# Gates on the expert's output, and a 0/1 scatter matrix in float32r instead of a gate matrix in float32

## Chip, cores and metric

One core of one Trainium2 chip. The metric is the device time of the kernel in microseconds, the median of repeated runs. One execution is taken by the hardware profiler; its times are those of the rows below.

## What is computed

The reference is a small transformer of three parts on 256 tokens of width 1024: two layers of a first kind (a dense feed-forward in the first layer, a mixture of experts in the second), and one layer of a second kind. The change lies in the mixture of experts. Each token goes to two of eight experts, and its output is the sum of theirs, weighted by its gates:

```python
top_v, top_i = lax.top_k(logits, TOP_K)                      # TOP_K = 2
top_w = jax.nn.softmax(top_v, axis=-1)
gates = jnp.sum(jax.nn.one_hot(top_i, N_EXPERTS) * top_w[..., None], axis=1)
y = jnp.zeros((B * S, D), jnp.float32)
for e in range(N_EXPERTS):                                   # 8 experts of width 3584
    y = y + gates[:, e:e + 1] * swiglu(xt, w_gate[e], w_up[e], w_down[e])
```

where `swiglu` is `(silu(x @ w_gate) * (x @ w_up)) @ w_down`, all in float32.

## The kernel before

All weights come through one stream of chunks of 128x2048 float32, 1 MB each, loaded by SyncE into six raw buffers (L291). A float32 product is made of float32r matmuls: each operand is split in a high part (rounded to float32r) and a low part (what is left), and three matmuls (L350 to L352: high by high, high by low, low by high) give the product. ScalarE makes the high part of a chunk (`hi`, L837, into `whi`), VectorE subtracts it from the raw chunk and so makes the low part (`lo`, L1158, into `wlo`). Both parts have three buffers, and `hi` of a chunk waits until TensorE has used the chunk three before it (semaphore `used`).

The expert stage (`experts`, one copy in the program of each engine) gathers up to 128 tokens of an expert into 128 slots with a 0/1 matrix (L486), and runs 14 units for each of 8 experts. A unit is 256 columns of the expert's width: two chunks of gate and up weights into PSUM bank 0, Silu on ScalarE (L928), the product `hs` on VectorE (L1295), two transposes on TensorE (`turn`, L515, into bank 1), the high part of the result on ScalarE (`hth`, L934) and the low part on VectorE (`htl`, L1301), and, one unit later, the down matmuls with a third chunk into banks 2 and 3. On TensorE a unit runs gate and up, then the down matmuls of the unit before, then `turn`.

The down matmuls of an expert's last unit run in unit j=0 of the next expert. At the end of that unit each engine's `outputs` follows: ScalarE copies bank 2 to the first half of the tile `r` (L921), VectorE copies the expert's row of the gate matrix `spread` to `spread_now` (L1286) and bank 3 to the second half of `r` (L1288). In unit j=1, TensorE waits for both (L549, L550) before its down matmuls write banks 2 and 3 again, and after `turn` it scatters (`scatter`, L533 to L539): for two tiles of tokens and two halves of the columns one float32 matmul, whose stationary operand is `spread_now` (slots by tokens, the gate where a slot holds a token, else 0) and whose moving operand is `r`. These sums stay in banks 4 to 7 over all experts; they are cleared once (`clear_sums`, L530).

The engines work in the order of their programs, with counting semaphores between them. After `outputs`, ScalarE goes on with `hi` of the next two chunks and then the Silu of unit j=1; VectorE goes on with `lo` of the same two chunks and then `hs`. After the last expert there is no further unit: evacuation, scatter and the layer norm follow one another.

Of the kernel before, what the change touches and what calls it, by code (L numbers as in the profile page):

```python
# [17 lines left out]
ALU = mybir.AluOpType  # L18
ACT = mybir.ActivationFunctionType
F32 = mybir.dt.float32  # L20
F32R = mybir.dt.float32r
I32 = mybir.dt.int32
AX = mybir.AxisListType.X

P = 128
T = 2
S = T * P
D = 1024
# [12 lines left out]
LB = 3 * UNROLL  # L41
# [15 lines left out]
D_FF, D_FFE, NE = 2816, 3584, 8  # L57
U_FF = D_FF // FU
U_E = D_FFE // FU
U_MOE = NE * U_E  # L60
# [119 lines left out]
def program(nc, stream, x_in, mem_in, pos_in, consts, route_in, cols_in, rows_in, ws_in, out):  # L180
    with ExitStack() as ctx:
        def sb(name, shape, dt=F32):
            return ctx.enter_context(nc.sbuf_tensor(name, shape, dt))
# [3 lines left out]
        def sem(name):  # L187
            if name not in sems:
                sems[name] = ctx.enter_context(nc.semaphore(name))
            return sems[name]  # L190
# [26 lines left out]
        r = sb("r", [P, T, D])  # L217
        xth = sb("xth", [P, KD, S], F32R)
        xtl = sb("xtl", [P, KD, S], F32R)
        h = sb("h", [P, T, D_IN])  # L220
        qc = sb("qc", [P, T, MLA_H, QD])
        kc = sb("kc", [P, T, MLA_H, QD])
        vc = sb("vc", [P, T, MLA_H, NOPE])
        qkt = sb("qkt", [P, 2, 512])
        prob = sb("prob", [P, 2, 512])
        probt = sb("probt", [P, 2, 512])
# [3 lines left out]
        cst = sb("cst", [P, CONST_W])  # L230
# [28 lines left out]

        onehot = hflat[:, 0:NE * S].rearrange("p (e t s) -> p e t s", e=NE, t=T)  # L260
        spread = hflat[:, NE * S:2 * NE * S].rearrange("p (e s) -> p e s", e=NE)
        spread_now = hflat[:, 2 * NE * S:2 * NE * S + S]
        route = hflat[:, 2 * NE * S + S:2 * NE * S + S + 4 * P].rearrange("p (n s) -> p n s", n=4)
        earlier, ones, slots, zeros = (route[:, n, :] for n in range(4))
        gated = r[:, :, :].rearrange("p t n -> p (t n)").rearrange("p (e t s) -> p e t s", e=NE, t=T)
# [12 lines left out]
        used = sem("used")  # L278

        def f32(ap):  # L280
            return ap.bitcast(F32)
# [65 lines left out]
        def _(pe):  # L347
# [129 lines left out]
            def experts():  # L477
# [49 lines left out]
                def clear_sums():  # L527
                    pe.wait_ge(sem("rt_spread"), 4)
                    for b in range(4, 8):
                        pe.matmul(ps[b][:, :], zeros[0:1, :], cst[0:1, 0:512], start=True, stop=False,  # L530
                                  skip_group_check=True)

                def scatter(q):  # L533

                    for t in range(T):
                        for n in range(2):
                            m = pe.matmul(ps[4 + 2 * t + n][:, :], spread_now[:, t * P:(t + 1) * P], r[:, q, n * 512:(n + 1) * 512],  # L537
                                          start=False, stop=False, skip_group_check=True)
                    m.then_inc(sem("e_sc"), 1)  # L539

                def unit(e, q, j, base, rounds, u):

                    gate_up(q, Chunk(base, rounds), Chunk(base + 1, rounds))
                    gathering = j in GATHER_AT and e is not None
                    if gathering:
                        pe.wait_ge(sem("e_ht"), u)
                        gather(e + 1, 1 - q, GATHER_AT.index(j), 1)
                    if j == 1 and not (isinstance(u, int) and u == 1):
                        pe.wait_ge(sem("e_oa"), e)  # L549
                        pe.wait_ge(sem("e_od"), e)  # L550
                    if not (isinstance(u, int) and u == 0):
                        down(Chunk(base + 2, rounds), u - 1, j == 1, j == 0)
                    if gathering:
                        pe.wait_ge(sem("e_gx"), 2 * (e + 1) + GATHER_AT.index(j) + 1)
                    turn(u)
                    if j == 1 and not (isinstance(u, int) and u == 1):
                        scatter(1 - q)

                def expert(e, q, rounds, last=False):
                    base = first_chunk - 1  # L560
# [26 lines left out]
                        expert(pair * 2 + 1 + s, 1 - s, (pair * 2 + 1 + s) * ROUNDS_E)  # L587
                expert(NE - 1, 1, (NE - 1) * ROUNDS_E, last=True)
                down(Chunk(first_chunk + 3 * U_MOE - 1), U_MOE - 1, False, True)
                pe.wait_ge(sem("e_oa"), NE)  # L590
                pe.wait_ge(sem("e_od"), NE)
                scatter(1)

            def heads(stage, work, masked):

# [227 lines left out]
        def _(act):  # L823
# [87 lines left out]
            def experts():  # L911
                first_chunk = AT["f1"]

                def gathered(q, g, n, bank):
                    act.wait_ge(sem("e_ga"), n)
                    act.activation(xth[:, 4 * g:4 * g + 4, q * P:(q + 1) * P], ps[bank][:, :].rearrange("p (k s) -> p k s", k=4),
                                   ACT.Copy).then_inc(sem("e_gh"), 1)

                def outputs(q, done):
                    act.wait_ge(*done)  # L920
                    act.activation(r[:, q, 0:512], ps[2][:, :], ACT.Copy).then_inc(sem("e_oa"), 1)  # L921

                def unit(e, q, j, base, rounds, u, chunks=3):
                    n = base + LEAD
                    for i in range(chunks - 1):
                        hi(Chunk(n + i, rounds))
                    act.wait_ge(used, base + LB * rounds + 2)
                    act.activation(sg[:, 0, :], ps[0][:, 0:FU], ACT.Silu).then_inc(sem("e_sg"), 1)  # L928
                    if j in GATHER_AT and e is not None:
                        g = GATHER_AT.index(j)  # L930
                        gathered(1 - q, g, 2 * (e + 1) + g + 1, 1)
                    hi(Chunk(n + chunks - 1, rounds))
                    act.wait_ge(sem("e_ut"), u + 1)
                    act.activation(hth[:, 0:2, 0:P], ps[1][:, 0:2 * P].rearrange("p (k s) -> p k s", k=2), ACT.Copy).then_inc(  # L934
                        sem("e_hh"), 1)
                    if j == 0 and chunks == 3:
                        outputs(1 - q, (used, base + LB * rounds + 3))

                def expert(e, q, rounds, last=False):
                    base = first_chunk - 1  # L940
                    ahead = None if last else e
                    if isinstance(e, int) and e == 0:
                        unit(e, q, 0, first_chunk, 0, 0, chunks=2)
                        for b in range(4):
                            act.wait_ge(sem("rt_turned"), b + 1)
                            act.activation(spread[:, 2 * b:2 * b + 2, :], ps[4 + b][:, :].rearrange("p (e s) -> p e s", e=2),
                                           ACT.Copy).then_inc(sem("rt_spread"), 1)
                    else:
                        unit(e, q, 0, base, rounds, U_E * e)
                    unit(e, q, 1, base + 3, rounds, U_E * e + 1)  # L950
                    for lo_u, hi_u in ((2, 6), (6, 10), (10, U_E)):
                        if lo_u == 6:
                            for j in range(lo_u, hi_u):
                                unit(ahead, q, j, base + 3 * j, rounds, U_E * e + j)
                            continue
                        with act.Fori(0, (hi_u - lo_u) // 2) as it:
                            for j in range(lo_u, lo_u + 2):
                                unit(None, q, -1, base + 3 * j, rounds + it, U_E * e + j + it * 2)

                for g in range(2):  # L960
                    gathered(0, g, g + 1, g)
                advance(first_chunk + LEAD - 1)
                expert(0, 0, 0)
                with act.Fori(0, (NE - 2) // 2) as pair:
                    for s in range(2):
                        expert(pair * 2 + 1 + s, 1 - s, (pair * 2 + 1 + s) * ROUNDS_E)
                expert(NE - 1, 1, (NE - 1) * ROUNDS_E, last=True)
                outputs(1, (used, first_chunk + 3 * U_MOE))
                cursor[0] = first_chunk + 3 * U_MOE - 1 + LEAD

            def heads(stage, work, last):
# [174 lines left out]
        def _(dve):  # L1146
# [127 lines left out]
            def experts():  # L1274
# [5 lines left out]
                    dve.tensor_tensor(xtl[:, 4 * g:4 * g + 4, cut], ps[bank][:, :].rearrange("p (k s) -> p k s", k=4),  # L1280
                                      f32(xth[:, 4 * g:4 * g + 4, cut]), ALU.subtract).then_inc(sem("e_gx"), 1)

                def outputs(e, q, done):
                    if not (isinstance(e, int) and e == 0):
                        dve.wait_ge(sem("e_sc"), e)
                    dve.tensor_copy(spread_now, spread[:, e, :])  # L1286
                    dve.wait_ge(*done)
                    dve.tensor_copy(r[:, q, 512:D], ps[3][:, :]).then_inc(sem("e_od"), 1)  # L1288

                def unit(e, q, j, base, rounds, u, chunks=3):  # L1290
                    n = base + LEAD
# [9 lines left out]
                    dve.tensor_tensor(htl[:, 0:2, 0:P], ps[1][:, 0:2 * P].rearrange("p (k s) -> p k s", k=2),  # L1301
                                      f32(hth[:, 0:2, 0:P]), ALU.subtract).then_inc(sem("e_ht"), 1)
                    if j == 0 and chunks == 3:
                        outputs(e - 1, 1 - q, (used, base + LB * rounds + 3))

                def expert(e, q, rounds, last=False):
                    base = first_chunk - 1
# [33 lines left out]
                    for s in range(2):  # L1341
                        expert(pair * 2 + 1 + s, 1 - s, (pair * 2 + 1 + s) * ROUNDS_E)
                expert(NE - 1, 1, (NE - 1) * ROUNDS_E, last=True)
                outputs(NE - 1, 1, (used, first_chunk + 3 * U_MOE))
                cursor[0] = first_chunk + 3 * U_MOE - 1 + LEAD

            def rotate(x1, x2, cos, sin, tmp):
# [118 lines left out]
            for l in range(DEPTH):  # L1466
# [54 lines left out]
                if l == 1:  # L1521
# [36 lines left out]
                    n = cursor[0]  # L1558
                    with dve.If(overfull == 0):
                        experts()  # L1560
                        dve.wait_ge(sem("e_sc"), NE)
                    with dve.Else():
                        cursor[0] = n
                        ffn("f1", U_MOE, gated=True)
# [274 lines left out]
```

## Time and profile before

| | |
|---|---|
| median of 3 runs | 2349.72 us (2345.93 to 2354.61) |
| span of the profiled execution | 2349.9 us |
| TensorE busy (matmul) | 2177.7 us, 93% |
| VectorE busy | 1539.9 us, 66% |
| ScalarE busy | 1260.3 us, 54% |
| chain that ended last | TensorE 89%, VectorE 6%, ScalarE 3% |
| HBM read | 531 MB, 227 GB/s over the span |

Shares of the span are means over stages of different kinds; the expert stage runs from about 636 to 1662 us and is the densest. The granted clock of TensorE has two levels in the rows, 1.00 (2.4 GHz) and 0.50 (1.2 GHz); a value between is a mean over a stretch with both. In the profile's names `prob` is the tile that holds the Silu, `probt` holds `hs`, `h` holds the gate matrix and its row, and `ps` is any PSUM bank.

### The profile page before, as it was taken

The page shows a single profiled execution, that of the slowest core. Times are in us where ns is not written, and L with a number is a line of the kernel's source. Part 1 is how long each engine was busy: PE and PEld are TensorE (multiplying, and loading weights), DVE is VectorE, ACT ScalarE, POOL GpSimd, SP SyncE. Part 2 cuts the span into 40 slices and gives each one's busy share as a digit, 9 for nine tenths or more (in the row PEclk, how much of TensorE's full clock was granted, in tenths as well). Part 3 has the DMA queues.
Part 4 walks back from the last instruction along what each step waited for, and adds up shares of the span by engine and source line. Part 5 has one row for each costly group of instructions (what it writes and reads, how often), then busy time and mean ns, then how long its engine had stood idle before and what let it go on. Part 6 is the DMA issues. An engine that isn't in the chain of part 4 may idle for free.

```text
span 2349.9 us, 27258 instructions
## 1 busy us (share of the span) xinstructions
PE 2177.7 (93%) x9892; PEld 1789.4 (76%) x9892; DVE 1539.9 (66%) x1558; ACT 1260.3 (54%) x1323; POOL 10.8 (0%) x24
## 2 busy tenths in 40 slices
PE   6978998998699999989999999999799888988997
PEld 5856886876578887878787888878588776877886
DVE  5555545644678888878887888888645564544443
ACT  4343343433367677767776677777443445434433
POOL 0000000000000000000000000000000000000000
PEclk9869999956799999999999999999899995999999
DMA  7304554411289999979997998999455350433550
GB/s 296 144 1 152 188 188 146 155 54 54 101 315 362 352 352 352 352 302 348 353 362 307 345 362 341 362 351 373 164 184 191 128 212 1 179 126 118 194 182 35
DMA packets 74407, 533.57 MB, mean 227 GB/s; under 512 B 8432, under 2 KB 8432, under 8 KB 10448
## 3 DMA queue, kind: packets, MB, share of 16 engines
q1 hardware_dynamic: 72000, 519.77, 58.6%
q0 software_dynamic: 2320, 12.56, 1.5%
q8 instruction: 65, 1.06, 0.2%
q14 instruction: 22, 0.18, 0.0%
HBM read 531.25 MB, written 1.05 MB: 227 GB/s over the span
## 4 chain that ended last, share of the span: by engine, by line
PE 89%; DVE 6%; ACT 3%; issue 1%; DMA 1%; POOL 0%; DVEq 0%; ACTq 0%; SPq 0%; POOLq 0%
PE ps L350 26%; PE ps L352 26%; PE ps L351 26%; PE ps L486 1%; PE ps L537 1%; PE ps L515 1%; PE ps L366 1%; PE ps L633 1%; PE ps L615 1%; PE ps L659 1%; PE ps L632 1%; PE ps L458 1%; ACT whi L837 1%; PE ps L641 1%; PE ps L661 1%
## 5 line engine op out<-in xcount | busy, mean ns | idle before, releaser
L1158 DVE TENSOR_TENSOR wlo<-raw,whi 128x2048 fp32r<-128x2048 f32 x500 | 1135.4, 2274 | 440.6 <-ACT whi L837 436.4
L837 ACT ACTIVATE whi<-raw 128x2048 fp32r<-128x2048 f32 x500 | 949.7, 1901 | 342.6 <-PE ps L352 332.2
L350 PE MATMUL ps<-whi,xth 128*128 128x512 f32 (+1 forms) x1872 | 749.3, 400 | 25.4 <-DVE wlo L1158 10.1
L352 PE MATMUL ps<-whi,xtl 128*128 128x512 f32 (+1 forms) x1872 | 731.8, 391 | 0.0
L351 PE MATMUL ps<-wlo,xth 128*128 128x512 f32 (+1 forms) x1872 | 731.0, 390 | 0.0
L350 PEld LDWEIGHTS ps<-whi,xth 128*128 128x128 f32 x1872 | 358.3, 191 | 100.7 <-issue 20.2
L352 PEld LDWEIGHTS ps<-whi,xtl 128*128 128x128 f32 x1872 | 357.8, 191 | 75.4
L351 PEld LDWEIGHTS ps<-wlo,xth 128*128 128x128 f32 x1872 | 359.0, 192 | 70.2 <-issue 1.7
L350 PE MATMUL ps<-whi,hth 128*128 128x512 f32 (+2 forms) x736 | 287.5, 391 | 6.6 <-DVE htl L1260 4.5
L352 PE MATMUL ps<-whi,htl 128*128 128x512 f32 (+2 forms) x736 | 286.6, 389 | 0.0
L351 PE MATMUL ps<-wlo,hth 128*128 128x512 f32 (+2 forms) x736 | 286.0, 389 | 0.0
L350 PEld LDWEIGHTS ps<-whi,hth 128*128 128x128 f32 x736 | 139.2, 189 | 35.0 <-issue 5.4
L352 PEld LDWEIGHTS ps<-whi,htl 128*128 128x128 f32 x736 | 139.1, 189 | 27.9
L351 PEld LDWEIGHTS ps<-wlo,hth 128*128 128x128 f32 x736 | 139.2, 189 | 27.3
L928 ACT ACTIVATE prob<-ps 128x256 f32<-128x256 f32 x112 | 43.0, 384 | 91.7 <-PE ps L352 91.7
L893 ACT ACTIVATE prob<-ps 128x256 f32<-128x256 f32 x66 | 21.7, 381 | 126.0 <-PE ps L352 126.0
L934 ACT ACTIVATE hth<-ps 128x256 fp32r<-128x256 f32 x112 | 43.1, 384 | 82.7 <-PE ps L515 82.7
L897 ACT ACTIVATE hth<-ps 128x512 fp32r<-128x512 f32 x33 | 19.8, 599 | 104.3 <-PE ps L458 104.3
L1255 DVE TENSOR_TENSOR probt<-prob,ps 128x256 f32<-128x256 f32 x66 | 24.9, 418 | 66.6 <-ACT prob L893 66.6
L1417 DVE SCALAR_TENSOR_TENSOR prob<-ps,cst 128x384 f32<-128x384 f32 x30 | 16.7, 557 | 67.8 <-PE ps L633 67.8
L1260 DVE TENSOR_TENSOR htl<-ps,hth 128x512 fp32r<-128x512 f32 x33 | 22.8, 691 | 55.3 <-ACT hth L897 55.3
L366 PE MATMUL ps<-cst,r 128*128 128x128 f32 x112 | 23.8, 400 | 34.3 <-DVE r L1234 22.1
(276 smaller groups left out, 1510.5 us busy)
## 6 DMA issues: line engine op xcount, KB each, us to landing
raw<-in_stream SPq DMA_DIRECT2D x493, 1024.0 KB, 4.8
bc<-in_rows POOLq DMA_DIRECT2D x5, 1024.0 KB, 5.1
cst<-in_consts POOLq DMA_DIRECT2D x1, 2180.0 KB, 12.6
raw<-in_stream SPq DMA_DIRECT2D x4, 384.0 KB, 3.1
raw<-in_stream SPq DMA_DIRECT2D x2, 576.0 KB, 3.6
r<-in_x POOLq DMA_DIRECT2D x2, 512.0 KB, 4.6
bc<-in_rows POOLq DMA_DIRECT2D x2, 512.0 KB, 4.4
bc<-in_mem POOLq DMA_DIRECT2D x1, 1024.0 KB, 5.1
```

The costliest lines, as they stand in the source:

```text
L350: pe.matmul(o, ah, bh, start=start, stop=False, skip_group_check=True)
L351: pe.matmul(o, ah, bl, start=False, stop=False, skip_group_check=True)
L352: return pe.matmul(o, al, bh, start=False, stop=stop, skip_group_check=True)
L366: m = pe.transpose(ps[banks[k // 2]][:, (k % 2) * S + t * P:(k % 2) * S + (t + 1) * P], src[:, t, k * P:(k + 1) * P], ident)
L458: m = pe.transpose(ps[2][:, k * S + t * P:k * S + (t + 1) * P], hs[:, t, k * P:(k + 1) * P], ident)
L486: m = pe.matmul(ps[bank][:, k * P:(k + 1) * P], x[:, t, (4 * g + k) * P:(4 * g + k + 1) * P], onehot[:, e, t, :], start=(t == 0), stop=(t ...
L515: m = pe.transpose(ps[1][:, k * P:(k + 1) * P], hs[:, 0, k * P:(k + 1) * P], ident)
L837: act.activation(whi[:, c.split, 0:c.width], raw[:, c.raw, 0:c.width], ACT.Copy).then_inc(hi_done, 1)
L928: act.activation(sg[:, 0, :], ps[0][:, 0:FU], ACT.Silu).then_inc(sem("e_sg"), 1)
L934: act.activation(hth[:, 0:2, 0:P], ps[1][:, 0:2 * P].rearrange("p (k s) -> p k s", k=2), ACT.Copy).then_inc(sem("e_hh"), 1)
L1158: dve.tensor_tensor(wlo[:, c.split, 0:c.width], raw[:, c.raw, 0:c.width], f32(whi[:, c.split, 0:c.width]), ALU.subtract).then_inc(lo_done, 1)
L1255: m = dve.tensor_tensor(hs[:, t, :], sg[:, t, :], ps[t][:, FU:2 * FU], ALU.mult)
```

## The change

VectorE no longer copies the gate row. It sums the row of each slot to one number per slot (`gate_now`; a slot holds one token, so the sum is its gate), and it makes a 0/1 matrix `picks` in float32r from the row. ScalarE evacuates both banks with the gate as its scale, into float32r (the high part of the gated output); VectorE then computes gate times bank minus the high part (the low part). The scatter is eight float32r matmuls, the 0/1 matrix by each of the two parts, in place of four float32 matmuls. ScalarE now waits for the gate (`e_gate`) and for the scatter before, VectorE waits for ScalarE's two copies (`e_oa`), and TensorE waits for VectorE's second subtract alone (`e_od`). `yparts` and `picks` lie in memory that the attention tiles of the layer have left.

```diff
+        yparts = nc.alloc_sbuf_tensor_at("yparts", [P, 2, D], F32R, offset=latent_heads)
+        picks = nc.alloc_sbuf_tensor_at("picks", [P, S], F32R, offset=latent_heads + 8 * D)
...
-        spread_now = hflat[:, 2 * NE * S:2 * NE * S + S]
+        gate_now = hflat[:, 2 * NE * S:2 * NE * S + 1]
...
                 def clear_sums():
                     pe.wait_ge(sem("rt_spread"), 4)
                     for b in range(4, 8):
-                        pe.matmul(ps[b][:, :], zeros[0:1, :], cst[0:1, 0:512], start=True, stop=False,
-                                  skip_group_check=True)
-
-                def scatter(q):
+                        m = pe.matmul(ps[b][:, :], zeros[0:1, :], cst[0:1, 0:512], start=True, stop=False,
+                                      skip_group_check=True)
+                    m.then_inc(sem("e_sc"), 1)
+
+                def scatter():
 
                     for t in range(T):
                         for n in range(2):
-                            m = pe.matmul(ps[4 + 2 * t + n][:, :], spread_now[:, t * P:(t + 1) * P], r[:, q, n * 512:(n + 1) * 512],
-                                          start=False, stop=False, skip_group_check=True)
+                            for part in range(2):
+                                m = pe.matmul(ps[4 + 2 * t + n][:, :], picks[:, t * P:(t + 1) * P],
+                                              yparts[:, part, n * 512:(n + 1) * 512], start=False, stop=False,
+                                              skip_group_check=True)
                     m.then_inc(sem("e_sc"), 1)
...
                     if j == 1 and not (isinstance(u, int) and u == 1):
-                        pe.wait_ge(sem("e_oa"), e)
                         pe.wait_ge(sem("e_od"), e)
...
-                def outputs(q, done):
+                def outputs(e, done):
                     act.wait_ge(*done)
-                    act.activation(r[:, q, 0:512], ps[2][:, :], ACT.Copy).then_inc(sem("e_oa"), 1)
+                    act.wait_ge(sem("e_sc"), e + 1)
+                    act.wait_ge(sem("e_gate"), e + 1)
+                    for n in range(2):
+                        act.activation(yparts[:, 0, n * 512:(n + 1) * 512], ps[2 + n][:, :], ACT.Copy,
+                                       scale=gate_now).then_inc(sem("e_oa"), 1)
...
-                def outputs(e, q, done):
-                    if not (isinstance(e, int) and e == 0):
-                        dve.wait_ge(sem("e_sc"), e)
-                    dve.tensor_copy(spread_now, spread[:, e, :])
+                def outputs(e, done):
+                    dve.wait_ge(sem("e_sc"), e + 1)
+                    dve.tensor_reduce(gate_now, spread[:, e, :], AX, ALU.add).then_inc(sem("e_gate"), 1)
+                    dve.tensor_scalar(picks[:, :], spread[:, e, :], 0.0, None, ALU.is_gt)
                     dve.wait_ge(*done)
-                    dve.tensor_copy(r[:, q, 512:D], ps[3][:, :]).then_inc(sem("e_od"), 1)
+                    for n in range(2):
+                        dve.wait_ge(sem("e_oa"), 2 * e + n + 1)
+                        m = dve.scalar_tensor_tensor(out=yparts[:, 1, n * 512:(n + 1) * 512], in0=ps[2 + n][:, :],
+                                                     scalar=gate_now, in1=f32(yparts[:, 0, n * 512:(n + 1) * 512]),
+                                                     op0=ALU.mult, op1=ALU.subtract)
+                    m.then_inc(sem("e_od"), 1)
```

The calls of `outputs` and `scatter` pass the expert's number in place of the half of `r`; the wait before the layer norm counts one more (`e_sc`, NE + 1).

## Rows read from the trace of the kernel before

**Rows 1.** Waits, 636 to 1665 us: who waited for whom, us, times, longest.

```profile
DVE wlo L1158 <- ACT whi L837: 148.8, 287, 7.8
ACT whi L837 <- PE ps L352: 104.4, 105, 8.2
...
PE ps L350 <- issue: 6.0, 1, 6.0
PE ps L350 <- DVE wlo L1158: 5.3, 1, 5.3
```

**Rows 2.** Busy time by stretch: PE, PEld, DVE, ACT, POOL; clock, DMA share, GB/s.

```profile
790.00:893.00 103.00, 103.00 (x481) 85.25 (x480) 90.16 (x63) 75.75 (x61) 0.00 (x0) 1.00 0.93 360
```

**Rows 3.** Chain that ended last, 775 to 783 us: start, duration in us, what.

```profile
776.70 3.44 PE ps L537 x8
...
781.07 0.23 PE ps L351
```

**Rows 4.** Timeline, first output inside the stage: start, us, operation, idle before it.

```profile
768.58 0.59 ACT L921 ACTIVATE r<-ps 128x512 f32<-128x512 f32 x1
...
769.06 3.94 ACT L837 ACTIVATE whi<-raw 128x2048 fp32r<-128x2048 f32 x2
...
769.79 0.42 DVE L1301 TENSOR_TENSOR htl<-ps,hth 128x256 fp32r<-128x256 f32 x1
...
770.12 0.29 DVE L1286 COPY h<-h 128x256 f32 x1
...
770.32 0.69 DVE L1288 COPY r<-ps 128x512 f32<-128x512 f32 x1
...
771.01 4.49 DVE L1158 TENSOR_TENSOR wlo<-raw,whi 128x2048 fp32r<-128x2048 f32 x2
...
773.37 0.39 PE L352 MATMUL ps<-whi,xtl 128*128 128x512 f32 x1
...
773.59 0.39 PE L350 MATMUL ps<-whi,hth 128*128 128x512 f32 x1
...
774.07 1.91 ACT L837 ACTIVATE whi<-raw 128x2048 fp32r<-128x2048 f32 x1
...
776.02 2.29 DVE L1158 TENSOR_TENSOR wlo<-raw,whi 128x2048 fp32r<-128x2048 f32 x1 [0.18 <-ACT whi L837]
```

**Rows 5.** Groups by line and form, whole span: count, busy us, mean ns, idle before.

```profile
L1430 DVE TENSOR_REDUCE nmax<-prob 128x1 f32<-128x256 f32 x30 | 12.3, 409 | 0.0
L1214 DVE SCALAR_TENSOR_TENSOR r<-resid,ps 128x512 f32<-128x512 f32 x16 | 10.3, 684 | 12.7 <-PE ps L352 8.2 <-PE ps L537 4.4
L855 ACT ACTIVATE xth<-ps,cols 128x256 fp32r<-128x256 f32 x64 | 24.3, 490 | 22.6 <-PE ps L366 15.7 <-PE ps L352 6.9
L934 ACT ACTIVATE hth<-ps 128x256 fp32r<-128x256 f32 x112 | 43.1, 384 | 82.7 <-PE ps L515 82.7
```

**Rows 6.** Timeline of TensorE: three matmuls behind a pause of about 2 us.

```profile
1649.82 0.47 PE L350 MATMUL ps<-whi,hth 128*128 128x512 f32 x1 [2.09 <-DVE htl L1301]
...
2015.68 0.35 PE L350 MATMUL ps<-xth,whi 128*128 128x256 f32 x1 [1.93 <-DVE xtl L1178]
...
2108.88 1.35 PE L797 MATMUL ps<-h,probt 128*128 128x256 f32 x5 [1.83 <-DVE probt L1685]
```

**Rows 7.** Busy time by stretch, the five microseconds behind each of these pauses.

```profile
1650.00:1655.00 5.00, 4.39 (x12) 2.94 (x11) 0.57 (x1) 0.58 (x1) 0.00 (x0) 0.66 0.68 262
2016.00:2021.00 5.00, 5.00 (x32) 5.00 (x31) 4.64 (x11) 2.67 (x7) 0.00 (x0) 0.66 0.16 66
2109.00:2114.00 5.00, 4.21 (x20) 3.25 (x20) 2.44 (x6) 0.28 (x2) 0.00 (x0) 1.00 0.46 190
```

**Rows 8.** Timeline, the end of the stage.

```profile
1649.25 0.42 DVE L1301 TENSOR_TENSOR htl<-ps,hth 128x256 fp32r<-128x256 f32 x1
...
1654.42 0.69 DVE L1288 COPY r<-ps 128x512 f32<-128x512 f32 x1 [4.55 <-PE ps L352]
...
1655.26 3.67 PE L537 MATMUL ps<-r,h 128*128 128x512 f32 x8 [0.88 <-DVE r L1288]
```

More of the change, by code:

```diff
@@ L220, in program @@
         h = sb("h", [P, T, D_IN])
+        latent_heads = nc.sbuf_base
         qc = sb("qc", [P, T, MLA_H, QD])
@@ L556, in unit @@
                     if j == 1 and not (isinstance(u, int) and u == 1):
-                        scatter(1 - q)
+                        scatter()
                 def expert(e, q, rounds, last=False):
@@ L589, in experts @@
                 down(Chunk(first_chunk + 3 * U_MOE - 1), U_MOE - 1, False, True)
-                pe.wait_ge(sem("e_oa"), NE)
                 pe.wait_ge(sem("e_od"), NE)
-                scatter(1)
+                scatter()
             def heads(stage, work, masked):
@@ L936, in unit @@
                     if j == 0 and chunks == 3:
-                        outputs(1 - q, (used, base + LB * rounds + 3))
+                        outputs(e - 1, (used, base + LB * rounds + 3))
                 def expert(e, q, rounds, last=False):
@@ L967, in experts @@
                 expert(NE - 1, 1, (NE - 1) * ROUNDS_E, last=True)
-                outputs(1, (used, first_chunk + 3 * U_MOE))
+                outputs(NE - 1, (used, first_chunk + 3 * U_MOE))
                 cursor[0] = first_chunk + 3 * U_MOE - 1 + LEAD
@@ L1303, in unit @@
                     if j == 0 and chunks == 3:
-                        outputs(e - 1, 1 - q, (used, base + LB * rounds + 3))
+                        outputs(e - 1, (used, base + LB * rounds + 3))
                 def expert(e, q, rounds, last=False):
@@ L1343, in experts @@
                 expert(NE - 1, 1, (NE - 1) * ROUNDS_E, last=True)
-                outputs(NE - 1, 1, (used, first_chunk + 3 * U_MOE))
+                outputs(NE - 1, (used, first_chunk + 3 * U_MOE))
                 cursor[0] = first_chunk + 3 * U_MOE - 1 + LEAD
@@ L1560, in _ @@
                         experts()
-                        dve.wait_ge(sem("e_sc"), NE)
+                        dve.wait_ge(sem("e_sc"), NE + 1)
                     with dve.Else():
```

## The prediction

> **What bounds the kernel now.** I read three views in this order. The waits of the expert stage (636 to 1665 us) come first: VectorE waits for ScalarE's split of the weights, ScalarE waits for TensorE to free a weight buffer, and TensorE itself hardly waits at all; two stalls of 5 to 6 us stand out [rows 1]. So the circle closes on TensorE. The busy time of one undisturbed stretch says the same: TensorE is busy in all of 103 us at full clock, VectorE in 90, ScalarE in 76, DMA 0.93 [rows 2]. The reader is to see both halves of this: TensorE sets the time, and VectorE, at 88%, has little to give away. The chain of work that ended last then prices the step that changes: one scatter holds the chain for 3.44 us, eight pieces of 0.43 us (each of its four float32 matmuls runs as two), where a float32r matmul of the same 128x512 shape holds it for 0.23 us [rows 3].
>
> The third thing to read is the order of the small work around an expert's output, because there the change adds waits. [Rows 4] show it for the first of seven experts inside the stage (the other six repeat it to within 0.1 us). The output is evacuated in unit j=0 of the next expert. ScalarE copies its half at 768.58 and goes straight on to the split of the next weight chunks at 769.06. VectorE is later, held by a long subtract: htl at 769.79, the copy of the gates' row at 770.12, its own half at 770.32, and then the subtracts for two chunks, at 771.01 and some 2.25 us later. The first of them ends at about 773.26, and TensorE begins on that chunk (the down matmuls of unit j=1) at 773.59. **The slack of that chunk is 0.33 us.**
>
> **The change part by part.**
>
> *Scatter.* Eight float32r matmuls of 0.23 us take the place of eight pieces of 0.43 us: 3.44 - 8 x 0.23 = 1.60 us less each time [rows 3]. Nothing else of TensorE's work changes; the increment behind the clearing of the sums and one wait fewer cost nothing there, since waits on things long past do not show as idle time. Seven scatters lie inside the full stretch and give 11.2 us; the eighth lies at the end and is counted below. If waits cost nothing, this is the whole effect.
>
> *The new wait of ScalarE.* Before, ScalarE copied its half as soon as the sum was ready. Now its first instruction needs the gate, which VectorE makes by a reduce that stands behind htl in VectorE's order. So the reduce can start at 770.12 at the earliest, where the copy of the gates' row stood. A reduce of 128x256 took 0.41 us [rows 5], so it ends at 770.53. From an engine's end to the start that it releases takes 0.04 us (ScalarE's split at 774.07 ends at 775.98, the subtract starts at 776.02 [rows 4]): ScalarE starts at 770.57, not 768.58.
>
> *Two evacuations instead of one on ScalarE.* From the plain 128x512 copy to the next start 0.48 us passed [rows 4]; a scale from memory may add 0.11 us, by the 128x256 forms with and without it (0.490 and 0.384 us [rows 5]). Back to back they seem to overlap, so I bound one by 0.48 and 0.59 us. Two bring the split of the next chunk to 771.53 to 771.75 us, in place of 769.06. Queued behind on ScalarE are this split, the next one and a Silu; the subtract on VectorE waits for the split, TensorE waits for the subtract, and SP's next load for the same subtract. The load has six raw buffers in hand and needs none of this time.
>
> *VectorE.* Its two gated subtracts run while ScalarE does the split. One of 128x512 costs 0.68 to 0.69 us (the same operation on a sum [rows 5], the copy [rows 4]); the second ends by about 772.8, before the split is there. The comparison that makes the 0/1 matrix lies in the time in which VectorE waits for ScalarE, and costs nothing; without that cover it would be some 0.3 us, like the copy at 770.12.
>
> *What is late next.* The split takes 1.91 us and the hand-over 0.04, the subtract 2.29 [rows 4]: the chunk is ready at 775.77 to 775.99. In the one comparable hand-over TensorE started 0.15 us after VectorE's end (htl from 1649.25 for 0.42 [rows 8], matmul at 1649.82 [rows 6]). TensorE therefore starts at 775.92 to 776.14 instead of 773.59: **2.33 to 2.55 us late, I take 2.45.** The following chunk's subtract ends about 2.3 us behind, long before TensorE gets to it; hs is ready at about 778.7, when the twelve down matmuls end; nothing else becomes late, and the delay is not won back, since TensorE works without a gap elsewhere.
>
> *The clock.* The matmul before the stall ends at 773.76 (773.37 + 0.39 [rows 4]), so the pause is 2.16 to 2.38 us. After a pause of 2.09 us, and after one of 1.93, the granted clock fell from its upper level (1.00, 2.4 GHz) to the lower (0.50, 1.2 GHz): its mean over the next five microseconds is 0.66, so 5 x 0.34 = 1.7 us are lost. After 1.83 us it stayed at 1.00 [rows 6, 7]. The first of these places is the same work as here: down matmuls after a packed unit. My pause lies above both, so I take the 1.7 us. [...]
>
> *The end of the stage.* There the gate is made ahead. The last sum is ready at 1654.42 [rows 8]; ScalarE's 0.59, VectorE's 0.69 and 0.60 more, with hand-overs of 0.04 and 0.15, put the scatter at 1656.49, against 1655.26: 1.2 us later, up to 1.45 with the dearer form of the copy. It is then 1.6 us shorter, unless the pause lowers the clock again (up to 0.9 us). I count nothing for the end, between -0.4 and +0.9.
>
> **The sum.** Seven times (2.45 + 1.7 - 1.6 = 2.55) is 17.9 us. The profiled execution spans 2349.9 us, with nothing to add around it; the median of the runs is 2349.72 (2345.93 to 2354.61). So 2349.7 + 17.9 = 2367.6, cut to whole microseconds: **2367 us.** The ends of the terms (delay 2.2 with a reduce as short as the copy at 770.12, or 2.55; clock 1.6 to 1.85 as the windows are laid; end -0.4 to +0.9) give 7 x 2.2 - 0.4 to 7 x 2.8 + 0.9, so 2365 to 2370, and the spread of the runs a few more on both sides: 2362 to 2373.
>
> **The rivals.**
>
> *The pause is too short to cost the clock.* For it: pauses of up to 1.83 us left the clock at 1.00 [rows 6, 7], and if the reduce and the two copies are cheaper than their nearest rows by a quarter of a microsecond in all, the pause is 1.9. Against it: the row with 2.09 us. Then 7 x (2.45 - 1.6) = 6 us remain: 2355.5, and 2353 to 2357 with the bounds.
>
> *The other side: the wait is absorbed.* Place: the split at 769.06. If ScalarE's late start were caught up before TensorE needs the chunk, the 1.6 us would stand: 2349.7 - 11.2 - 0.3 = 2338 us. It decides at a delay of 1.6 us: under it the change gains. Against it: the slack is 0.33 us, and the chain split, subtract, matmul behind the new wait has no piece that runs beside another. It needs the gate to come 0.8 us before VectorE has done htl.
>
> *Worse, or not what it says.* If the scatter's matmuls did not get the 0.23 us (a new weight load for each; but the same pairs in the gate and up matmuls hold it), the 1.6 us would go: 7 x 4.15 = 29, 2379 us. And the two stalls of 5.3 and 6.0 us [rows 1] hang on where code and buffers stand at that moment; another one of them puts the forecast at 2373.
>
> **How the numbers follow.** Forecast 0.62; pause without the clock 0.17; absorbed 0.09; worse 0.12. From 2353 to 2376 only the absorbed case and most of the dearest are left out, some 0.17. A measurement of this kernel can tell about 0.5% from no change, 11.7 us. Slower by more: the forecast and the worse cases, 0.74. Within: the second rival and half of the absorbed case, which lies right on the bound, 0.21. Faster: 0.05.
>
> **What the profile will show.** Right: in unit j=1 of seven experts TensorE waits 2.2 to 2.4 us for the subtract of the weights, ScalarE waits about 1.9 us for the gate's reduce, and the granted clock is 0.5 for some 3.4 us behind each; the scatter takes 1.84 us of the chain. Wrong: no wait of TensorE there (the split was caught up), a wait without the fall of the clock, or scatter matmuls above 0.23 us.

## The result: 0.5% slower, at about half the forecast cost

| | before | changed |
|---|---|---|
| median of 20 runs each | 2344.98 us | 2355.46 us |
| ratio, 95% interval | | 1.0048, 1.0029 to 1.0067 |
| span of the profiled execution | 2349.9 us | 2353.9 us |
| expert stage in that execution | 1033.1 us | 1041.3 us |

The changed kernel is slower by 0.48%, 6.8 to 15.7 us by the interval. That is the direction that was forecast, and the time lies in the stated range of 2353 to 2376 us. But it lies under the 2362 to 2373 us that the forecast gave itself, and 2367 us was too high by 12: the likeliest case was the wrong one, and the second rival (the pauses without the clock, 2355.5 us) came nearest. That the rival's number was met to 0.1 us is luck: it was 6 us on top of 2349.7 us, and the change measured 10.5 us on top of 2344.98. Of the 12 us, 4.7 belong to that lower base and not to the change.

The spans of two executions differ by more than the change does, mostly because of what precedes the expert stage: in two executions of the changed kernel the spans are 2353.9 and 2338.4 us and the stage starts at 619.05 and at 605.02. So the table and all that follows set stage against stage: from the first gate matmul of the first expert to the first sum of the layer norm behind the last. Busy time by stretch, this stage before the change and after it (columns as in [rows 2]; the second number is the length):

```profile
626.47:1659.54 1033.07, 1014.60 (x4568) 823.57 (x4568) 864.68 (x620) 721.74 (x586) 0.00 (x0) 0.99 0.89 341
```

```profile
619.05:1660.33 1041.28, 1005.48 (x4568) 824.29 (x4568) 873.11 (x635) 726.30 (x594) 0.00 (x0) 0.99 0.88 338
```

The stage grew by 8.2 us and TensorE worked 9.1 us less in it: the scatter did become cheaper, and more than that was given back as idle time. The waits of the changed kernel's stage say where (who waited for whom: us, times, longest):

```profile
PE ps L353 <- DVE wlo L1166: 25.1, 8, 5.7
ACT yparts L928 <- DVE h L1293: 13.8, 7, 2.0
DVE yparts L1298 <- ACT yparts L928: 9.6, 8, 5.0
...
PE ps L353 <- issue: 2.4, 1, 2.4
PE ps L542 <- DVE yparts L1298: 2.3, 1, 2.3
```

TensorE's wait for the weights' low part is met 8 times here: the two old stalls, of which [rows 1] have one under this wait and one under "issue", and six new pauses. The seventh new one is the 2.4 us under "issue", with no releaser shown. ScalarE waits for the gate at seven outputs, 13.8 us in all. The first of them in order of time, to be laid beside [rows 4]:

```profile
762.74 0.41 DVE L1293 TENSOR_REDUCE h<-h 128x1 f32 x1
...
763.27 1.27 ACT L928 ACTIVATE yparts<-ps,h 128x512 fp32r<-128x512 f32 x2 [1.97 <-DVE h L1293]
...
764.00 1.41 DVE L1298 SCALAR_TENSOR_TENSOR yparts<-ps,h,yparts 128x512 fp32r<-128x512 f32 x2 [0.64 <-ACT yparts L928]
...
764.43 3.71 ACT L841 ACTIVATE whi<-raw 128x2048 fp32r<-128x2048 f32 x2
...
766.37 4.49 DVE L1166 TENSOR_TENSOR wlo<-raw,whi 128x2048 fp32r<-128x2048 f32 x2 [0.97 <-ACT whi L841]
...
768.72 0.50 PE L353 MATMUL ps<-whi,hth 128*128 128x512 f32 x1 [2.37 <-DVE wlo L1166]
...
773.29 2.10 PE L542 MATMUL ps<-yparts,picks 128*128 128x512 f32 x8
```

Read downwards it is the forecast chain: reduce, ScalarE 1.97 us late, two copies that hold ScalarE for 1.16 us, the split, the subtract, and TensorE after a pause of 2.37 us. The seven pauses measure 2.34 to 2.40 us. The chain that ended last gives the new price of the scatter, 1.85 us against 3.44 [rows 3], and shows that at this output the clock was low on the way to it (0.43 us for a matmul of 0.23):

```profile
770.28 0.43 PE ps L354
...
773.54 1.85 PE ps L542 x8
```

Behind the other outputs it was not. Busy time by stretch, the five microseconds behind the first and the second output (the clock is the third number from the end):

```profile
769.00:774.00 5.00, 5.00 (x17) 3.92 (x17) 4.40 (x4) 1.64 (x3) 0.00 (x0) 0.66 0.81 303
897.00:902.00 5.00, 5.00 (x24) 4.06 (x23) 4.47 (x5) 3.05 (x3) 0.00 (x0) 1.00 0.91 326
```

The five others show 1.00 as well. **Seven pauses, one fall of the clock.**

### The profile page after: what moved, and what is told of

Its sections match the earlier page's. It is cut to its first block, busy times and chain, and to the rows that moved or that the text cites. A ratio compares the mean times of both kernels' runs of the same rounds, so it can differ in the third digit from the quotient of the medians.

```text
span 2353.9 us, 27296 instructions
## 1 busy us (share of the span) xinstructions
PE 2164.1 (92%) x9892; PEld 1785.8 (76%) x9892; DVE 1548.4 (66%) x1574; ACT 1264.8 (54%) x1331; POOL 10.8 (0%) x24
## 4 chain that ended last, share of the span: by engine, by line
PE 87%; DVE 7%; ACT 4%; issue 1%; DMA 1%; ACTq 0%; DVEq 0%; POOL 0%; SPq 0%; POOLq 0%
PE ps L353 25%; PE ps L355 25%; PE ps L354 25%; ACT whi L841 2%; DVE wlo L1166 1%; PE ps L489 1%; PE ps L518 1%; PE ps L369 1%; PE ps L619 1%; PE ps L637 1%; PE ps L663 1%; PE ps L542 1%; PE ps L636 1%; PE ps L461 1%; PE ps L645 1%
## 5 line engine op out<-in xcount | busy, mean ns | idle before, releaser
L353 PE MATMUL ps<-whi,hth 128*128 128x512 f32 (+2 forms) x736 | 289.1, 393 | 23.1 <-DVE wlo L1166 14.1
L354 PEld LDWEIGHTS ps<-wlo,hth 128*128 128x128 f32 x736 | 139.7, 190 | 27.3
## 6 DMA issues: line engine op xcount, KB each, us to landing
cst<-in_consts POOLq DMA_DIRECT2D x1, 2180.0 KB, 12.6
```

Source lines behind the costliest of these rows:

```text
L353: pe.matmul(o, ah, bh, start=start, stop=False, skip_group_check=True)
L354: pe.matmul(o, ah, bl, start=False, stop=False, skip_group_check=True)
```

## The experiments

Two questions were open. Is it the wait for the gate that makes the pauses, or the longer evacuation? And why did the clock fall once, when each pause was longer than one of 1.93 and one of 2.09 us behind which it fell [rows 6, 7]? All stages in the table are measured as above; "falls" counts the outputs, of seven, behind which the five microseconds show a lowered clock; "none" is no pause of 0.25 us or more. Each stage is that of one profiled execution.

| kernel | pause at an output, us | falls | stage, us | against before | ratio of times (95%) |
|---|---|---|---|---|---|
| before | none | | 1033.1 | | |
| changed | 2.34 to 2.40 | 1 | 1041.3 | +8.2 | 1.0048 (1.0029 to 1.0067) |
| again | 2.34 to 2.38 | 1 | 1041.6 | +8.5 | 1.0035 (1.0007 to 1.0063) |
| scatter_only | none | | 1018.3 | -14.7 | 0.9951 (0.9916 to 0.9985) |
| wait_only | 1.52 to 1.73 | 0 | 1044.0 | +10.9 | 1.0034 (1.0005 to 1.0062) |
| hoist | 0.27 to 0.31 | 0 | 1027.2 | -5.9 | 0.9983 (0.9959 to 1.0008) |
| halves | none | | 1019.1 | -14.0 | 0.9944 (0.9917 to 0.9970) |
| short | 2.01 to 2.07 | 4 | 1045.3 | +12.2 | single run |
| plus1 | 2.66 to 2.71 | 2 | 1044.3 | +11.2 | single run |
| plus3 | 3.31 to 3.39 | 5 | 1053.8 | +20.7 | 1.0100 (1.0028 to 1.0173) |
| shift | 2.34 to 2.40 | 1 | 1045.0 | +11.9 | single run |
| shift2 | 2.34 to 2.40 | 0 | 1041.7 | +8.6 | single run |

The clock's part of a stage can be told apart. Added up over the stage, the clock was low for 27.3 us before, 30.7 in both profiles of the changed kernel and in `shift2`, 23.9 in `scatter_only`, `wait_only` and `halves`, 30.2 in `hoist` and `plus1`, 34.1 in `shift`, 44.4 in `short` and 46.5 in `plus3`; at half the clock, about half of this time is lost. Besides the outputs, it is the two stalls, the end of the stage and (in `shift`) the clearing of the sums that make the difference, so 1.7 us between two stages need not come from the outputs.

### scatter_only: the new scatter without the new waits

```diff
-    act.activation(r[:, q, 0:512], ps[2][:, :], ACT.Copy)
+    act.activation(yhalf[:, q, 0:512], ps[2][:, :], ACT.Copy)        # yhalf, picks: float32r
...
-    dve.tensor_copy(spread_now, spread[:, e, :])
+    dve.tensor_copy(picks[:, :], spread[:, e, :])
...
-    m = pe.matmul(sums, spread_now[...], r[:, q, ...])
+    for part in range(2):
+        m = pe.matmul(sums, picks[...], yhalf[:, q, ...])
```

> The kernel before, with its own evacuation and waits, but the output is rounded to float32r on leaving PSUM and the scatter is eight float32r matmuls. It leaves out the low part of the output and adds the high part twice, so the time is that of the new scatter without the new waits. Theory: the scatter holds the chain for 1.84 us, not 3.44; no pause in unit j=1; 8 x 1.6 = 12.8 us less than the kernel before (ratio 0.9945). Rival (the saving is not passed on, because the weights' split then becomes the bound): TensorE waits up to 1.6 us for a subtract behind the scatter, and the time is that of the kernel before within 3 us.

The chain of this kernel holds the scatter for:

```profile
770.25 1.84 PE ps L541 x8
```

No pause at an output, and the time is 0.49% under the kernel before (0.15 to 0.84). The saving of 1.6 us is real and is passed on; the rival falls. The stage shows 14.7 us instead of 12.8 because behind the last pause of the stage the clock stayed up in this execution, where it fell before [rows 7]; without the 1.7 us of that fall it is 13.0.

### wait_only: the new wait without the new scatter

```diff
-    dve.tensor_copy(spread_now, spread[:, e, :])
+    dve.tensor_copy(spread_now, spread[:, e, :]).then_inc(sem("e_gate"), 1)
...
     act.wait_ge(*done)
+    act.wait_ge(sem("e_gate"), e + 1)
     act.activation(r[:, q, 0:512], ps[2][:, :], ACT.Copy)
```

> The kernel before with one wait more: ScalarE's copy of its half waits for VectorE's copy of the gates' row, as in the changed kernel it waits for the reduce. Nothing else is changed. Theory: ScalarE starts at the end of that copy, 1.87 us later than before; the next split, subtract and down matmuls follow; TensorE's pause is about 1.6 us in seven of seven, 7 x 1.75 = 12 us more than the kernel before (ratio 1.005), and 1.7 us more for each pause behind which the clock falls; I expect none to two such. Rival (the wait itself is covered, and the cost comes from the longer evacuation): no pause above 0.5 us, and the time of the kernel before within 3 us.

Its timeline at the first output, ScalarE's copy and then TensorE:

```profile
758.23 0.60 ACT L922 ACTIVATE r<-ps 128x512 f32<-128x512 f32 x1 [1.81 <-DVE h L1287]
...
763.01 0.50 PE L350 MATMUL ps<-whi,hth 128*128 128x512 f32 x1 [1.52 <-DVE wlo L1159]
```

One semaphore that sends ScalarE 1.81 us later costs TensorE 1.52 to 1.55 us at six outputs and 1.73 at one, and 10.9 us in the stage (12 were expected). Here too the clock stayed up behind the last pause of the stage; at the low-clock time of before it would be 12.6. The wait is not covered. The time is 0.34% longer (0.05 to 0.62).

### hoist: the gate made ahead

```diff
+GATE_AT = 7
...
     def outputs(e, done):
-        dve.wait_ge(sem("e_sc"), e + 1)
-        dve.tensor_reduce(gate_now, ...).then_inc(sem("e_gate"), 1)
-        dve.tensor_scalar(picks[:, :], ...)
         dve.wait_ge(*done)
...
     dve.tensor_tensor(hs[:, 0, :], ...)
+    if j == GATE_AT and own is not None:
+        gate(own)                                # the three lines above
```

> The changed kernel, but the reduce that makes the gate and the 0/1 matrix stand in unit j=7 of the expert's own units, so that the gate is ready before its output. Theory (the cost is ScalarE's wait for the gate, by its delay of the next chunk and by the clock's falls behind the pause): ScalarE evacuates as soon as the sum is ready, two copies end 0.6 us later than one did, VectorE's two subtracts end at 0.4 us later than its two copies did; TensorE's pause falls from 2.4 us to 0.3 to 0.6, the clock falls behind none of the seven, and the scatter's 1.6 us remain: 7 x (0.5 - 1.6) = -8 us against the kernel before, about 2337 where that has 2345 (ratio 0.9965). Rival (what slows the changed kernel isn't the wait but the second evacuation and the two subtracts themselves): the pause stays above 1.5 us and the time within 3 us of the changed kernel's.

The same chain in its timeline, with the gate at hand:

```profile
762.47 1.26 ACT L929 ACTIVATE yparts<-ps,h 128x512 fp32r<-128x512 f32 x2
...
764.02 1.40 DVE L1301 SCALAR_TENSOR_TENSOR yparts<-ps,h,yparts 128x512 fp32r<-128x512 f32 x2
...
765.57 4.50 DVE L1167 TENSOR_TENSOR wlo<-raw,whi 128x2048 fp32r<-128x2048 f32 x2
...
767.92 0.51 PE L354 MATMUL ps<-whi,hth 128*128 128x512 f32 x1 [0.27 <-DVE wlo L1167]
```

ScalarE no longer waits and the pause shrinks from 2.36 to 0.27 us. The stage is 14.1 us shorter than in the changed kernel, 5.9 shorter than before. So in the stage the place of two small instructions on VectorE made the difference between loss and gain; with the gate at hand the two copies and two subtracts cost 0.3 us of pause. The measured ratio of 0.9983 is higher than the 0.9965 that I expected, which its interval still holds; the time alone doesn't tell it from the kernel before.

### again: is it the same pause that brings the clock down?

The changed kernel, unchanged, for a second profile.

> The changed kernel once more, for a second profile. Theory (the fall of the clock behind a pause of 2.37 us is a matter of when the pause comes, not of the work): seven pauses of 2.3 to 2.4 us again, with falls behind one to five of them, not behind the same ones as in the first profile; 6 us + 1.7 us a fall above the kernel before. Rival (the one fall belongs to the first expert): a fall behind the first pause alone again.

Again one fall, and again behind the first pause. My expectation (other pauses) was wrong in this, the rival (the first output has something of its own) was right as far as this run goes.

### short, plus1, plus3: other lengths of the pause

`short` puts the reduce ahead of `htl`, `plus1` and `plus3` put one and three idle reduces ahead of it:

```diff
 # plus3 (plus1: range(1))
+    for i in range(3):
+        dve.tensor_reduce(idle[:, i:i + 1], spread[:, e, :], AX, ALU.add)
     dve.tensor_reduce(gate_now, ...).then_inc(sem("e_gate"), 1)
```

```diff
 # short
     lo(Chunk(n + chunks - 1, rounds))
+    if j == 0 and chunks == 3:
+        gate(e - 1)
     dve.wait_ge(sem("e_hh"), u + 1)
```

> The changed kernel with the reduce ahead of htl in VectorE's order: the gate is ready 0.33 us sooner. Theory: seven pauses of 2.0 to 2.1 us, falls of the clock behind none to two of them. Rival (the fall belongs to the first output of the stage): a fall behind the first pause alone.

> The changed kernel with one reduce more (0.41 us) ahead of the one that makes the gate. Theory: seven pauses of 2.75 to 2.8 us; the clock falls behind more than one of them, by when they come, I expect two to five. Rival (the fall belongs to the first output of the stage, whatever the pause): a fall behind the first pause alone.

> The changed kernel with three reduces more (0.41 us each) ahead of the one that makes the gate: ScalarE's wait is 1.2 us longer. Theory (the pause is ScalarE's wait passed on, and a longer pause brings the clock down more often): seven pauses of 3.5 to 3.7 us, the clock falls behind each of the seven; against the kernel before 7 x (2.45 + 1.23 - 1.6 + 1.7) + 1 = 27 us, ratio 1.0117. Rival (the clock's falls have nothing to do with these pauses): at most one of seven falls, 7 x 2.1 + 1 + 1.7 = 17 us, ratio 1.0075.

`short` is the telling one. Five microseconds behind its first four outputs:

```profile
776.00:781.00 5.00, 4.96 (x16) 3.89 (x17) 4.72 (x3) 1.62 (x2) 0.00 (x0) 0.66 0.73 270
903.00:908.00 5.00, 4.66 (x15) 3.66 (x15) 5.00 (x4) 1.83 (x2) 0.00 (x0) 0.66 0.67 247
1039.00:1044.00 5.00, 4.68 (x15) 3.69 (x16) 5.00 (x4) 1.81 (x2) 0.00 (x0) 0.66 0.63 238
1167.00:1172.00 5.00, 5.00 (x24) 4.10 (x23) 4.66 (x4) 3.22 (x3) 0.00 (x0) 1.00 0.80 290
```

Three falls here and a fourth behind the sixth output. The pauses are shorter by a third of a microsecond and the clock falls four times instead of once; the three falls more cost 5.1 us and the shorter pauses give back 2.3. The stage is 4 us *longer* than in the changed kernel, of which 1.7 us are a longer low stretch behind one of the stalls and not the outputs'. `plus1` has falls behind the first and the fifth output, `plus3` behind the first four and the sixth (behind the fourth the clock was low for all five microseconds). In order of length (1.5, 2.0, 2.4, 2.7, 3.3 us) the falls are 0, 4, 1, 2, 5 of seven: I expected them to rise with the length, and they don't. The rival, a fall behind the first output alone, falls with them. `plus3` was expected with seven falls and pauses of 3.5 to 3.7 us; it has five and 3.3, since the idle reduces overlap in part and add 0.32 us each, and its ratio of 1.0100 is under the 1.0117 expected. The interval holds that value and the rival's 1.0075, so the time does not tell them apart; the five falls do.

### shift and shift2: the same pauses at another moment

`shift` doubles two of the clearing matmuls behind the first expert's second unit; `shift2` doubles a gather (eight pairs of matmuls) in the first expert's unit 6.

```diff
 # shift
-    for b in range(4, 8):
+    for b in (4, 5, 4, 5, 6, 7):
         m = pe.matmul(ps[b][:, :], zeros[0:1, :], cst[0:1, 0:512], ...)
```

```diff
 # shift2
     if gathering:
         pe.wait_ge(sem("e_ht"), u)
+        if isinstance(e, int) and j == 6:
+            gather(e + 1, 1 - q, GATHER_AT.index(j), 1, ready=False)
         gather(e + 1, 1 - q, GATHER_AT.index(j), 1)
```

> The changed kernel with two of the four clearing matmuls done twice, after the first expert's second unit: all outputs of the stage come 1.7 us later behind the last change of the clock before them, nothing else. Theory (at this length of the pause the fall hangs on when the pause comes): pauses of 2.3 to 2.4 us as before, but another pattern of falls than the first alone (none, or others). Rival (the first output of the stage has a fall of its own): a fall behind the first pause alone, as in both profiles of the changed kernel.

> The changed kernel, with the eight gathering matmul pairs in unit j=6 of the first expert done twice: TensorE is busy for 1.8 us more at full clock, so the seven outputs come 1.8 us later behind the last change of the clock before them, with nothing else changed. Theory (which pauses the clock falls behind is set by when they come): pauses of 2.3 to 2.4 us, no fall behind the first. Rival (the first output of the stage has a fall of its own): a fall behind the first pause alone, as in both profiles of the changed kernel.

`shift` tells nothing by itself: one fall behind the first pause again, but it didn't do what it was meant to. The clearing matmuls, in the changed kernel and here, and the clock in `shift`:

```profile
640.60 4.82 PE L533 MATMUL ps<-cst,h 1*128 1x512 f32 x8
```

```profile
644.36 8.25 PE L533 MATMUL ps<-cst,h 1*128 1x512 f32 x12
```

```profile
647.00:657.00 10.00, 10.00 (x18) 5.17 (x17) 1.97 (x1) 0.00 (x0) 0.00 (x0) 0.50 0.60 228
```

The clock falls 2.4 us after the clearing starts, so the added matmuls ran at the low clock and took twice their time. The first output came 3.4 us later and not 1.7, and the last change of the clock before it moved along. `shift2` adds its 1.8 us where the clock is up. TensorE at the first output, and the five microseconds behind it:

```profile
771.31 0.50 PE L353 MATMUL ps<-whi,hth 128*128 128x512 f32 x1 [2.35 <-DVE wlo L1169]
```

```profile
771.00:776.00 5.00, 4.69 (x21) 3.84 (x22) 5.00 (x5) 3.18 (x3) 0.00 (x0) 1.00 0.70 256
```

The same pause, the same work before and behind it, 1.8 us later, and no fall; none behind the six others either. So in this execution the first output has no fall of its own, which speaks for the moment deciding as well as the length. That it repeats between executions fits this: in both profiles of the changed kernel the first output's matmuls start 140.28 us after those behind the stall that opens the stage (628.44 to 768.72, 614.40 to 754.68), so the moment was the same; in `shift2` it is 142.06 us (629.25 to 771.31). But `shift2` is one profile, and chance is not excluded by it.

That length alone does not decide is shown more broadly by the last pause of the stage. It is 2.09 us in all twelve profiles, before the same matmuls [rows 6]. The clock fell behind it in seven of them and stayed up in five (`scatter_only`, `wait_only`, `halves`, `plus1`, `plus3`). In `wait_only` its timeline, and the busy time by stretch behind it, to be laid beside [rows 6, 7]:

```profile
1650.04 0.47 PE L350 MATMUL ps<-whi,hth 128*128 128x512 f32 x1 [2.09 <-DVE htl L1302]
```

```profile
1650.00:1655.00 5.00, 4.09 (x15) 2.81 (x16) 0.78 (x2) 0.60 (x1) 0.00 (x0) 1.00 0.78 300
```

The two other pauses of [rows 6] came out alike in all twelve: always a fall behind 1.93 us, never one behind 1.83. What rule picks the moments was not settled here.

### halves: the two halves of the output leave PSUM apart

On top of `hoist`: ScalarE copies the first half, splits the next chunk and then copies the second half; VectorE follows in that order and makes `hs` ahead of the second chunk's subtract; TensorE waits for each half where it needs the bank, and scatters by halves of the columns.

```diff
 # ScalarE, unit j=1 (VectorE alike, with hs ahead of the second lo)
     for i in range(chunks - 1):
         hi(Chunk(n + i, rounds))
+        if i == 0 and j == 1 and e is not None and not (isinstance(e, int) and e == 0):
+            outputs(e - 1, (used, base + LB * rounds), (1,))
...
 # TensorE, down
     for n in range(2):
+        if emptied is not None:
+            pe.wait_ge(sem("e_od"), 2 * emptied + n + 1)
...
 # TensorE, scatter
-    for t in range(T):
-        for n in range(2):
+    for n in range(2):
+        if done is not None:
+            pe.wait_ge(sem("e_od"), done + n + 1)
+        for t in range(T):
```

> The gate is made ahead, as in the run named hoist, and the two halves of the output leave PSUM apart: ScalarE copies the first half, splits the next chunk, then copies the second half; VectorE follows in the same order and does hs ahead of the second chunk's subtract; TensorE waits for each half before it writes that bank, and scatters by halves. Theory (what the changed kernel lost was only the chunk held behind the evacuation): no pause of TensorE over 0.3 us at the seven outputs, the scatter's 1.6 us remain whole; the end of the stage loses less than the 0.95 us that the changed kernel lost there; the stage 7 x 1.6 = 11 us shorter than in the kernel before, ratio 0.995. Rival (VectorE's 0.5 us more of work per output has to be paid somewhere): the pause moves to the transposes or the next chunk, and the stage is no shorter than with hoist (6 us under the kernel before), ratio 0.9975.

VectorE and ScalarE at its first output:

```profile
760.09 0.74 DVE L1305 SCALAR_TENSOR_TENSOR yparts<-ps,h,yparts 128x512 fp32r<-128x512 f32 x1
760.94 0.69 ACT L931 ACTIVATE yparts<-ps,h 128x512 fp32r<-128x512 f32 x1
761.08 2.29 DVE L1171 TENSOR_TENSOR wlo<-raw,whi 128x2048 fp32r<-128x2048 f32 x1 [0.24 <-ACT whi L844]
...
763.29 0.74 DVE L1305 SCALAR_TENSOR_TENSOR yparts<-ps,h,yparts 128x512 fp32r<-128x512 f32 x1
```

The next chunk's subtract starts 0.99 us after the first half's, in place of 2.37 us after it in the changed kernel (766.37 against 764.00), and TensorE shows no pause at any of the seven outputs. The stage is 14.0 us shorter than before and the time 0.56% (0.30 to 0.83): it beats both kernels. Of the 14.0 us, 1.7 are again the clock that stayed up behind the last pause; with the same low-clock time, `halves` is within 0.7 us of `scatter_only`, the kernel without any new wait. VectorE's half microsecond more per output does not show in the stage. At the end of the stage the scatter of the first half starts while the second is still being made, and the pause there is 1.64 us, not 2.29.

## Why the prediction was right in direction and wrong in size

**The scatter** was expected at 1.84 us and is 1.85; 1.6 us less each time, shown alone by `scatter_only`.

**The wait and the evacuation.** ScalarE was to start 1.99 us later (770.57 against 768.58) and to wait about 1.9 us, and it waits 1.97; two copies were to hold it for 0.96 to 1.18 us and hold it for 1.16; the pause was to be 2.16 to 2.38 us and is 2.34 to 2.40. The bounds from the nearest rows held, at their upper ends (the longest pause lies 0.02 us above): the copies with a scale from memory follow each other after 0.57 to 0.59 us, the plain one is followed after 0.48. `wait_only` and `hoist` show from both sides that the place of the gate in VectorE's order is the main cause, and the pause adds up: 1.52 us in `wait_only`, 0.16 for a wait of 1.97 us in place of 1.81, and 0.67 for an evacuation of 1.16 us in place of 0.49, make 2.35.

**The clock is the step that failed.** The prediction said "My pause lies above both, so I take the 1.7 us", and took it seven times: 11.9 of the 17.9 us. The price was right (0.66 over five microseconds, as in [rows 7]); the count was wrong, 1 of 7 in two executions. The three pauses of [rows 6] were read as if length alone decided, with a point somewhere between 1.83 and 1.93 us. `short` has falls behind four of seven at 2.0 us, `shift2` none of seven at 2.35, so no such point exists for these lengths. The rows of before held no two pauses of like length with unlike outcomes, and three rows are too few for a rule; the pause of 2.09 us, on which the step leaned most, brought the clock down in only seven of the twelve profiles.

**The end of the stage** was counted at nothing, within -0.4 to +0.9. From the start of the evacuation to the layer norm's first sum it takes 6.07 us in the changed kernel, against 5.12 (1654.42 to 1659.54) before:

```profile
1654.26 1.27 ACT L928 ACTIVATE yparts<-ps,h 128x512 fp32r<-128x512 f32 x2 [6.28 <-PE ps L355]
...
1656.52 3.56 PE L542 MATMUL ps<-yparts,picks 128*128 128x512 f32 x8 [2.29 <-DVE yparts L1298]
1660.33 2.60 DVE L1222 SCALAR_TENSOR_TENSOR r<-resid,ps 128x512 f32<-128x512 f32 x4 [3.87 <-PE ps L542]
```

The start is 1.4 us later, as bounded, and the pause of 2.29 us did bring the clock down: 3.56 us for matmuls that need 2.10 inside the stage. So the end cost 0.95 us, the upper end of the range (+0.9), where I had taken nothing.

**The sum with the right count.** A pause of 2.36 us, measured from the modelled end of the matmul before, is a start 2.53 us late (0.17 us lie between that end and the undelayed start [rows 4]). Seven times 2.53 - 1.59 is 6.6 us, one fall 1.7, the end 0.95: 9.2 us. The stages show 8.2 and 8.5. Behind the second of the old stalls the clock was low for 3.4 us in both profiles of the changed kernel and for 6.8 before, which takes 1.7 us from the 9.2 and does not come from the outputs; what is left, 7.5, is within a microsecond of the stages. Without the clock (half of the 30.7 and 27.3 us taken off) the stage grew by 6.5 and 6.8 us, so the part that is pauses against scatter was worked out rightly. The measured 6.8 to 15.7 us hold both.

**The rivals.** The second (pauses without the clock) was nearly the case, but not for its reason: the pause was as long as forecast, and pauses of 2.0 us brought the clock down oftener than those of 2.35. The absorbed case was ruled out by the slack of 0.33 us, and `hoist` and `halves` show what it took to make it true: the gate well ahead, and the next chunk's split between the two halves.

## What to carry to other kernels

When a step moves from the bound engine to helpers that feed it, first read the slack of the next item in the helpers' queues (here 0.33 us at 88% load); an evacuation that waits for a small result of another engine passes the wait on to everything behind it. The cure was cheap here (`halves`): make the small result some units earlier, and put the urgent work of the queue between the parts of the evacuation. And price a pause of TensorE first by its own length; the fall of the clock behind it should stand in the range, not in every term, unless rows show it for that length at several places.

## What the runs showed of the hardware that was not expected

For pauses of TensorE of 2.0 to 3.3 us in packed float32r work, the number of falls of the granted clock from 1.00 (2.4 GHz) to 0.50 (1.2 GHz) did not rise steadily with the length: 4 of 7 at 2.0 us, 1 of 7 at 2.35 (in three profiles, each time the first; 0 of 7 when TensorE had worked 1.8 us more before), 2 of 7 at 2.7, 5 of 7 at 3.3, none of 7 at 1.5 to 1.7. One and the same pause of 2.09 us brought the clock down in seven of twelve executions. The clock also fell 2.4 us after the clearing of the sums began (to 0.50, from 643.0 to 649.9 us in the changed kernel), where TensorE had no pause at all but ran matmuls that use one row of the array; no run here separates this cause from others.
